# Hybrid decoder layer on eight cores: the order of the first loads, and the last norm sums and roots

## Chip, cores and metric

One Trainium2 chip, eight cores, one program; each core has 4096 of the 32768 tokens and every weight. The metric is the device time of the slowest core in microseconds (us), as the median of several executions. The cores do not exchange data; the halo of 128 tokens that a core needs is recomputed.

## The reference, cut to what matters

```python
h = h + 0.5 * swiglu(rms_norm(h, g_ffn1), w_ffn1_in, w_ffn1_out)
u = rms_norm(h, g_mix)              # then sliding-window attention and a gated convolution
h = h + concat(rms_norm(attn), rms_norm(conv)) @ w_mix_out
h = h + memory_cross_attention(rms_norm(h, g_xattn), rms_norm(mem, g_mem), w_xq, w_xkv, w_xo)
h = h + 0.5 * swiglu(rms_norm(h, g_ffn2), w_ffn2_in, w_ffn2_out)
out = rms_norm(h, g_final)          # y * rsqrt(mean(y*y) + eps) * gain
```

Width 1024, inner width 2816, x in float32, matmuls in bfloat16 with float32 sums. The change touches the first `rms_norm` of the first FFN (its input loads), the projection of the memory tokens to keys (its weights, `xk`), and the final `rms_norm`.

## The kernel before, in words

Activations lie feature by feature: 128 features on the partitions, eight such groups (kc), tokens along the row. A core's tokens are four tiles of 1024, each in two halves `s` of 512. A half is loaded in four parts `q` of two feature groups: 128 partitions x 1024 float32, 512 KB.

**Jobs and slots.** `JOBS` (line 159) lists eight FFN jobs, four of FFN 1 and four of FFN 2. `job_units(j)` writes out a job's matmul units: `g` and `u` (gate and up, eight matmuls each) for the 22 column blocks, and `o` (output, eleven matmuls each); job 0 has units `gh` and `oh` for the halo besides. One unit is one slot. `plan()` gives every other step (norm sums, attention, loads) a slot number; there are 4 slots ahead of the first unit (`PRE`) and 16 behind the last. Each engine's program walks through the slots in order and takes from each what is its own: TensorE first the slot's steps and then its unit, ScalarE and VectorE first the part that belongs to the unit of the slot before and then the steps. Semaphores tie the engines together; on an engine nothing overtakes.

**A norm.** Step `sq`: ScalarE squares a part into `sqn` (line 1056). Step `ss`: TensorE multiplies it with ones into a PSUM bank (`sums_of`, line 741, eight small matmuls), and VectorE adds it to `sm` (lines 1275, 1277). Step `root`: GpSimd takes mean, power -1/2 and a split into two bfloat16 halves (lines 1640 to 1662). Step `bc`: TensorE spreads the roots over the partitions (`spread`, line 754, eight matmuls) into a bank and ScalarE copies the bank to `rs` in SBUF (`spread_out`, line 1065). Then VectorE scales: step `xn` (`scale`, line 1289) for a layer's input, step `fin` (`final`, line 1301) for the output, two instructions for each part; `direct(ck)` names the norms whose scaling reads the bank itself, with no copy. Pool `"x"` is banks 6 and 5 in turn.

**The loads.** SyncE issues x, h and all stores. At the start these are the four parts of half 0 of x into `hF`, the gains `gcol`, the four parts of half 1, the halo `hh`; later `mst` (memory tokens) at slot 8. GpSimd issues all weights, float32 in HBM and bfloat16 in SBUF (lines 1646 to 1653), 512 KB each as landed. `tile_loads()` sorts them by a slot `gone`, and GpSimd issues a load when it comes to the first slot above `gone`, ahead of that slot's own steps (the root of half 0 is a step of slot 1). Weight tile i of the FFN ring (six places): -1, 1, 2, 3, 4, 5 for the first six; for the mix ring, when the tile under it has been read, but not over `AHEAD` = 90 slots before it is used. The first four tiles of the mix ring are the key weights `xk`; they have nothing under them and are used from slot 33 on.

**The start.** Slots 0 to 3 make the norm of half 0. Slots 4 to 7 hold the first four units and the sums of half 1: the sum of its part q stands ahead of the unit of slot 5 + q. So TensorE can't start its fifth unit (slot 8) before the last part of half 1 has come, been squared and summed. Weight tile c serves the units of column block c: tile 0 slots 4 and 5, tile 1 slots 6 and 7, tile 2 slots 8 and 9.

**The end.** Job 7 is the last. Its closing units are `o` with n = 1: half 0 (slots L-7 to L-4), half 1 (slots L-3 to L), L the last unit. VectorE adds each to `hF` (line 1261). When both groups of a part are added, at unit `last(s, q)`, its square comes at `last` + 2 and its sum at `last` + 4; half 0 has its `bc` at slot L + 1, its `fin` at L + 2 and L + 3; half 1 has its last sum and its root at L + 4, its `bc` at L + 5, its `fin` at L + 6 and L + 7. Four stores for each half follow their `fin`.

## Time and profile before

| | us |
|---|---|
| three runs | 2758.71, 2763.32, 3222.92 |
| median of them | 2763.32 |
| the profiled execution, device time | 2754.34 |
| its span, first to last instruction of the slowest core (core 3) | 2752.8 |
| spans of its cores | 2734.5 to 2752.8 |
| core 3: TensorE busy | 2641.5 (96%) |
| core 3: VectorE, ScalarE, GpSimd busy | 1542.9, 800.6, 350.4 |

The profiled execution took 2754.34 us and its span is 1.5 us less, which is what lies around the first and the last instruction. It is 9.0 us under the median of the three runs. A time in the rows is in us from the first instruction, if ns doesn't stand by it. PE is TensorE's matmuls, PEld its weight loads, DVE VectorE, ACT ScalarE, POOL GpSimd, SPq SyncE's issuing of DMAs.

### The profile page before, as it was taken

How to read it: one execution, taken by the hardware profiler on the slowest of the kernel's cores; microseconds unless marked ns; L12 is line 12 of the kernel's file. 1: busy time of each engine (PE TensorE's matmuls, PEld its weight loads, DVE VectorE, ACT ScalarE, POOL GpSimd, SP SyncE). 2: the span in 40 equal slices, each digit the busy share in tenths (PEclk: the TensorE clock that was granted, in tenths of full speed). 3: DMA queues.
4: the chain of work that ended last, by engine and by line, in shares of the span. 5: the costliest groups of instructions: out<-in, count | busy, mean ns of one | idle time of the engine just before them, and what ended most of it. 6: DMA issues, size and time to landing. Idle time of an engine off the chain costs nothing.

```text
span 2752.8 us, 46427 instructions; the slowest of 8 cores (2734.5 to 2752.8 us)
## 1 busy us (share of the span) xinstructions
PE 2641.5 (96%) x15594; PEld 1311.9 (48%) x15594; DVE 1542.9 (56%) x3250; ACT 800.6 (29%) x1784; POOL 350.4 (13%) x699
## 2 busy tenths in 40 slices
PE   4999989999999999999999999899999999999997
PEld 2554544454445445544544455445544544454443
DVE  2643467456655675566457645664477656555333
ACT  2223224233332233333322323232233422332011
POOL 1111011111110111101111111011101110111000
PEclk9999999999999999999999999999999999999998
DMA  7678877567875847777479647693765795446552
GB/s 167 114 150 155 188 133 186 120 136 163 173 181 130 171 100 192 169 161 164 96 182 229 122 100 164 159 217 90 165 121 125 192 222 116 83 113 156 116 88 77
DMA packets 159477, 405.21 MB, mean 147 GB/s; under 512 B 13840, under 2 KB 19600, under 8 KB 159248
## 3 DMA queue, kind: packets, MB, share of 16 engines
q0 software_dynamic: 68288, 235.14, 48.1%
q1 hardware_dynamic: 90960, 167.11, 19.7%
q8 instruction: 132, 2.16, 0.3%
q14 instruction: 97, 0.79, 0.1%
HBM read 548.05 MB, written 55.71 MB: 219 GB/s over the span
## 4 chain that ended last, share of the span: by engine, by line
PE 90%; DMA 4%; DVE 3%; issue 1%; ACT 0%; POOL 0%; DVEq 0%; SPq 0%; POOLq 0%; ACTq 0%
PE ps L686 42%; PE ps L678 39%; PE ps L944 4%; DMA hF<-x 2%; DMA xst<-h 1%; DMA xst<-x 1%; PE ps L741 1%; PE ps L882 1%; DVE uF L1289 1%; DMA vo<-stage 1%; PE ps L919 1%; PE ps L908 1%; PE ps L754 1%; PE ps L896 1%; DVE hF L1301 1%
## 5 line engine op out<-in xcount | busy, mean ns | idle before, releaser
L686 PE MATMUL ps<-uF,wt 128*128 128x512 bf16 x5632 | 1293.6, 381 | 15.0 <-DVE uF L1289 5.9
L686 PEld LDWEIGHTS ps<-uF,wt 128*128 128x128 bf16 x5632 | 541.1, 98 | 648.0 <-issue 40.0
L678 PE MATMUL ps<-act,wt 128*128 128x512 bf16 x2816 | 632.2, 379 | 0.0
L1043 ACT ACTIVATE sg<-ps 128x512 f32<-128x512 f32 (+1 forms) x374 | 216.0, 578 | 960.9 <-PE ps L686 865.3
L678 PEld LDWEIGHTS ps<-act,wt 128*128 128x128 bf16 x2816 | 270.1, 98 | 311.7 <-issue 3.4
L1235 DVE SCALAR_TENSOR_TENSOR sg<-sg,ps 128x512 f32<-128x512 f32 (+1 forms) x374 | 247.2, 661 | 239.0 <-ACT sg L1043 237.6
L1261 DVE SCALAR_TENSOR_TENSOR hF<-ps,hF 128x512 f32<-128x512 f32 x256 | 176.7, 690 | 281.5 <-PE ps L678 265.7
L1245 DVE TENSOR_TENSOR act<-sg,ps 128x512 bf16<-128x512 f32 x352 | 242.2, 688 | 137.2 <-PE ps L686 115.8
L678 PE MATMUL ps<-uM,wt 128*128 128x512 bf16 x1024 | 246.6, 384 | 13.4 <-DVE mx L1580 9.0
L1653 POOL DMA_DIRECT2D wt<-w_ffn_in x176 | 96.5, 553 | 666.1 <-PE ps L678 273.6
L678 PEld LDWEIGHTS ps<-uM,wt 128*128 128x128 bf16 x1024 | 96.1, 99 | 136.0 <-issue 32.4
L1056 ACT ACTIVATE sqn<-hF 128x1024 bf16<-128x1024 f32 x72 | 76.0, 1056 | 220.7 <-DVE hF L1261 174.5
L678 PE MATMUL ps<-wt,uM 128*128 128x256 bf16 (+1 forms) x1280 | 137.8, 262 | 0.0
L1653 POOL DMA_DIRECT2D wt<-w_ffn_out x96 | 51.6, 537 | 593.5 <-PE ps L686 418.4
L678 PEld LDWEIGHTS ps<-wt,uM 128*128 128x128 bf16 x1280 | 113.7, 98 | 19.9
L944 PE MATMUL ps<-mixT,wt 128*128 128x512 bf16 x512 | 120.9, 379 | 0.0
L678 PE MATMUL ps<-mixT,wt 128*128 128x512 bf16 x512 | 115.7, 379 | 0.0
L1056 ACT ACTIVATE sqn<-hM 128x1024 bf16<-128x1024 f32 x64 | 67.5, 1055 | 136.5 <-PE ps L741 59.8
L1117 ACT ACTIVATE pfour<-ps,soft 128x128 f32<-128x128 f32 x256 | 90.8, 370 | 52.0 <-DVE soft L1426 50.0
L1497 DVE TENSOR_TENSOR hM<-ps,hM 128x512 f32<-128x512 f32 x64 | 44.3, 691 | 109.5 <-PE ps L944 91.7
L1402 DVE TENSOR_REDUCE soft<-ps 128x2 f32<-128x512 f32 x64 | 44.3, 692 | 84.7 <-PE ps L678 84.7
L1289 DVE SCALAR_TENSOR_TENSOR uF<-xst,gcol,rs 128x512 bf16<-128x512 f32 x104 | 73.2, 745 | 22.5 <-DMA xst<-x 13.0
(178 smaller groups left out, 2108.7 us busy)
## 6 DMA issues: line engine op xcount, KB each, us to landing
wt<-w_ffn_in POOLq DMA_DIRECT2D x176, 512.0 KB, 9.2
wt<-w_ffn_out POOLq DMA_DIRECT2D x64, 512.0 KB, 6.8
xst<-h SPq DMA_DIRECT2D x56, 512.0 KB, 7.1
xst<-x SPq DMA_DIRECT2D x48, 512.0 KB, 7.8
hF<-x SPq DMA_DIRECT2D x32, 512.0 KB, 23.4
wt<-w_cx POOLq DMA_DIRECT2D x32, 512.0 KB, 9.5
h<-hF SPq DMA_DIRECT2D x16, 1024.0 KB, 13.6
wt<-w_mo POOLq DMA_DIRECT2D x32, 512.0 KB, 8.5
```

The lines of the kernel that those rows point to most:

```text
L678: m = e.matmul(out, lhsT=a, rhs=b, start=i == 0, stop=i == len(pairs) - 1)
L686: m = e.matmul(out, lhsT=a, rhs=b, start=i == 0, stop=i == len(pairs) - 1)
L944: m = e.matmul(ps[:, b, :], lhsT=wv[i][:, kc, r0:r0 + 128], rhs=mixT[:, part * 4 + kc, :], start=i == 0 and kc == 0, stop=i == 1 and kc == 3)
L1043: e.activation(out=t[:, 0:n], in_=ps[:, B.of(unit), 0:n], func=AF.Tanh, scale=0.5).then_inc(*act_gate.tick(("sg", unit)))
L1056: e.activation(out=sq_dst(nk, q)[:, :, :], in_=src, func=AF.Square).then_inc(*act_norm.tick(("sq", nk, q), *([("xread", nk, q)] if nk[0] = ...
L1117: m = e.activation(out=pf4[f][:, n, :], in_=ps[:, B.of(key), h2 * 256 + 128:h2 * 256 + 256], func=AF.Exp, bias=soft[i][:, 0, n:n + 1], acc ...
L1235: e.scalar_tensor_tensor(out=t[:, 0:n], in0=t[:, 0:n], scalar=1.0, in1=ps[:, B.of(gate), 0:n], op0=ALU.add, op1=ALU.mult).then_inc(*dve_ff ...
L1245: e.tensor_tensor(out=dst, in0=t[:, 0:n], in1=up, op=ALU.mult).then_inc(*dve_ffn.tick(("free", unit), ("sgread", gate), ("act", j, c, s)))
L1261: e.scalar_tensor_tensor(out=dst, in0=ps[:, B.of(unit), :], scalar=0.25, in1=dst, op0=ALU.mult, op1=ALU.add).then_inc(*dve_ffn.tick(("free ...
L1289: m = e.scalar_tensor_tensor(out=dst[:, i, :], in0=src[:, i, :], scalar=gcol[:, g:g + 1], in1=row, op0=ALU.mult, op1=ALU.mult)
L1402: e.tensor_reduce(out=t[:, 5, 0:2], in_=ps[:, B.of(key), :].rearrange("p (h n) -> p h n", h=2), axis=AX.X, op=ALU.max, negate=True).then_i ...
L1653: e.dma_start(out=t[:, :, :], in_=tile_src(key).rearrange("p (k n) -> p k n", n=t.shape[2])).then_inc(*landed.tick(("tile", key)))
```

## The change

Four edits. (1) The four `xk` tiles get `gone` = 9, 12, 15, 18, so GpSimd issues them at slots 10, 13, 16 and 19, and no longer at slot 0. (2) Weight tiles 1 to 5 of the FFN ring get 0, 0, 1, 2, 3 for 1, 2, 3, 4, 5, and the load of tile 1 waits until the fourth part of half 0 of x has landed. (3) The gains are issued behind the first part of x, not behind the fourth. (4) In job 7 squares and sums stand at `last` + 1 and `last` + 2; half 0 has its root at L - 2, its `bc` at L, its `fin` at L + 1, L + 2 and twice L + 3; half 1 has its root at L + 2, its `bc` at L + 4, its `fin` at L + 4 and L + 5; both `bc` of job 7 use banks 3 and 4, and `final` reads the bank: the two copies of ScalarE go. For the other jobs the new expressions give the slots of before.

```diff
--- before.py
+++ after.py
@@ -272,18 +272,19 @@
         last = lambda s, q: at["o", j, 1, q // 2, s, 2 * q + 1]
 
         for s in range(2):
-            sq = [last(s, q) + 2 for q in range(4)]
+            sq = [last(s, q) + (1 if j == 7 else 2) for q in range(4)]
             nk = ("H1" if st == "f1" else "F", t, s)
-            sums(nk, sq, [k + 2 for k in sq], sq[3] + 2)
+            sums(nk, sq, [k + (1 if j == 7 else 2) for k in sq], sq[3] + (1 if j == 7 else 2))
             if st == "f1":
                 for n in range(2):
                     put(last(s, 2 * n + 1) + 2, "store", j, n, s)
             else:
-                ck, k = ("FIN", t, s), sq[3] + (4 if j == 7 else 6)
-                put(k - 1 if j == 7 else k + 1, "bc", ck)
+                ck, k = ("FIN", t, s), sq[3] + 6
+                put(sq[3] + 3 if j == 7 else k + 1, "bc", ck)
                 for q in range(4):
-                    put(k + (q // 2 if j == 7 else 2 + q), "fin", ck, q)
-                    put(k + (q // 2 if j == 7 else 3 + q), "store", j, q, s)
+                    f = sq[3] + ((4, 5, 6, 6) if s == 0 else (3, 3, 4, 4))[q] if j == 7 else k + 2 + q
+                    put(f, "fin", ck, q)
+                    put(f if j == 7 else f + 1, "store", j, q, s)
         if j:
             for q in range(4):
                 for s in range(2):
@@ -580,7 +581,7 @@
     r_rs = Ring(2)
 
     def direct(ck):
-        return ck[0] in ("XH", "NH", "MEM")
+        return ck[0] in ("XH", "NH", "MEM") or ck[:2] == ("FIN", 3)
 
     for kinds in steps:
         for kind, *a in kinds:
@@ -745,7 +746,7 @@
         def spread(ck):
 
             key, nk = ("bc", ck), root_of(ck)
-            b = open_bank(key, "x")
+            b = open_bank(key, 3 + ck[2] if ck[:2] == ("FIN", 3) else "x")
             t = smb[r_sm.of(nk)]
             for s in seen.need(("halves", nk), ("consts",)):
                 e.wait_ge(*s)
@@ -1294,12 +1295,12 @@
             t, s = ck[1], ck[2]
             j = job_of("f2", t)
             row, dst = root_row(ck), pair(hF, q, s)
-            for x in seen.need(("rs", ck), ("sq", ("F", t, s), q)):
+            for x in seen.need(("bank", ("bc", ck)) if direct(ck) else ("rs", ck), ("sq", ("F", t, s), q)):
                 e.wait_ge(*x)
             for i in range(2):
                 g = GC_FIN + 2 * q + i
                 m = e.scalar_tensor_tensor(out=dst[:, i, :], in0=dst[:, i, :], scalar=gcol[:, g:g + 1], in1=row, op0=ALU.mult, op1=ALU.mult)
-                m.then_inc(*dve_norm.tick(*([("fin", j, q, s), ("rsread", ck)] if i else [])))
+                m.then_inc(*dve_norm.tick(*([("fin", j, q, s), ("rsread", ck)] if i else []), *([("free", ("bc", ck))] if direct(ck) and i and q == 3 else [])))
 
         def mscale(H, part, i):
 
@@ -1626,9 +1627,9 @@
                 t = ring.of[key]
                 gone = max([ring.of[k]["to"] for k in t["under"]], default=-1)
                 if ring is tF:
-                    gone = max(gone, (-1, 1, 2, 3, 4, 5)[t["i"]] if t["i"] < 6 else -1)
+                    gone = max(gone, (-1, 0, 0, 1, 2, 3)[t["i"]] if t["i"] < 6 else -1)
                 else:
-                    gone = max(gone, t["from"] - AHEAD)
+                    gone = max(gone, t["from"] - AHEAD, PRE + 5 + 3 * t["i"] if t["i"] < 4 else -1)
                 out.append((gone, t["from"], key, sems[t["i"] % len(sems)], t["under"]))
         return sorted(out, key=lambda t: t[:2])
 
@@ -1646,6 +1647,7 @@
 
         def load(key, landed, under):
             for s in seen.need(*[("tileread", k) for k in under],
+                               *([("hF", 0, 3, 0)] if key == (0, "in", 1) else []),
                                *([("prodst", 7), ("prodst", 6)] if key[1] == "kq" else []),
                                *([("prodst", 15), ("prodst", 14)] if key[1] == "vo" else [])):
                 e.wait_ge(*s)
@@ -1753,9 +1755,10 @@
                     e.dma_start(out=cosT[p, 0:128], in_=cos_d.ap()[0:32, 1024:1152]).then_inc(*s_csh.tick(("csh",)))
                     e.dma_start(out=sinT[p, 0:128], in_=sin_d.ap()[0:32, 1024:1152]).then_inc(*s_csh.tick(("csh",)))
 
-        for q in range(4):
+        load_hF(0, 0, 0)
+        e.dma_start(out=gcol[:, :], in_=gcol_d.ap()).then_inc(*s_const[2].tick(("gcol",)))
+        for q in range(1, 4):
             load_hF(0, q, 0)
-        e.dma_start(out=gcol[:, :], in_=gcol_d.ap()).then_inc(*s_const[2].tick(("gcol",)))
         for q in range(4):
             load_hF(0, q, 1)
         e.dma_start(out=hh[:, :, :], in_=xh_d.ap().rearrange("p (k n) -> p k n", k=KC)).then_inc(*s_hF[8].tick(("hF", 0, 8)))
```

## Rows read from the trace of the kernel before

**Rows 1.** The cores: span and mean granted TensorE clock.
```profile
core 1: 2734.5 us, clock 0.993
core 3: 2752.8 us, clock 0.990
```

**Rows 2.** The page: the chain that ended last, by engine.
```profile
PE 90%; DMA 4%; DVE 3%; issue 1%; ACT 0%; POOL 0%; DVEq 0%; SPq 0%; POOLq 0%; ACTq 0%
```

**Rows 3.** Chain of waits of core 3, 0 to 80 us: start, us, what.
```profile
5.69 41.58 DMA hF<-x
...
47.35 1.06 ACT sqn L1056
...
48.55 0.35 PE ps L741 x8
```

**Rows 4.** Timeline of core 3, 0 to 60 us: start, us, what, [idle before, releaser].
```profile
1.06 1.96 SPq L1702 DMA_DIRECT2D hF<-x  x4
...
2.31 0.54 POOL L1653 DMA_DIRECT2D wt<-w_ffn_in  x1
2.84 2.13 POOL L1653 DMA_DIRECT2D wt<-w_xk  x4
...
3.68 3.01 SPq L1702 DMA_DIRECT2D hF<-x  x4
...
23.11 1.06 ACT L1056 ACTIVATE sqn<-hF 128x1024 bf16<-128x1024 f32 x1 [6.87 <-DMA hF<-x]
...
27.52 2.78 POOL L1653 DMA_DIRECT2D wt<-w_ffn_in  x5 [0.24 <-issue]
...
30.95 1.01 PE L686 MATMUL ps<-uF,wt 128*128 128x512 bf16 x2 [2.41 <-DVE uF L1289]
...
38.55 1.89 PE L686 MATMUL ps<-uF,wt 128*128 128x512 bf16 x8
```

**Rows 5.** DMAs to landing: x half 0, x half 1, tile 0 with xk, tiles 1 to 5.
```profile
DMA to landing us min/median/max: 3.8/9.6/20.4
DMA to landing us min/median/max: 27.2/30.9/41.6
DMA to landing us min/median/max: 12.0/18.8/25.6
DMA to landing us min/median/max: 9.9/19.0/26.1
```

**Rows 6.** Core 3 by stretches: busy time and count of each engine, granted clock, DMA share, GB/s.
```profile
28.00:32.00 4.00, 1.55 (x8) 0.41 (x5) 2.61 (x4) 1.61 (x2) 3.36 (x7) 1.00 1.03 325
...
48.00:60.00 12.00, 11.26 (x52) 5.09 (x53) 5.98 (x10) 3.14 (x5) 1.61 (x4) 0.73 0.66 146
60.00:76.00 16.00, 14.87 (x91) 7.03 (x89) 9.69 (x21) 2.39 (x4) 1.12 (x4) 1.00 0.00 1
```

**Rows 7.** Timeline of core 3, 2690 to 2753 us, the end.
```profile
2722.47 0.69 DVE L1261 SCALAR_TENSOR_TENSOR hF<-ps,hF 128x512 f32<-128x512 f32 x1 [1.82 <-PE ps L678]
2723.31 1.06 ACT L1056 ACTIVATE sqn<-hF 128x1024 bf16<-128x1024 f32 x1 [3.89 <-DVE hF L1261]
...
2724.57 0.34 PE L741 MATMUL ps<-ones,sqn 128*128 128x1 bf16 x8
...
2732.37 0.69 DVE L1261 SCALAR_TENSOR_TENSOR hF<-ps,hF 128x512 f32<-128x512 f32 x1 [1.82 <-PE ps L678]
...
2739.79 0.15 DVE L1277 TENSOR_TENSOR sm<-sm,ps 128x4 f32<-128x4 f32 x1
...
2743.42 0.59 ACT L1065 COPY rs<-ps 128x512 f32<-128x512 f32 x1 [8.23 <-PE ps L754]
2744.11 5.39 DVE L1301 SCALAR_TENSOR_TENSOR hF<-hF,gcol,rs 128x512 f32<-128x512 f32 x8 [4.17 <-ACT rs L1065]
```

**Rows 8.** Chain of waits of core 3, 1400 to 1460 us.
```profile
1410.16 0.45 PE ps L754 x8
...
1415.20 14.84 DMA xst<-x
```

**Rows 9.** Core 1: timeline, then its chain in 1200 to 1600 us.
```profile
44.26 0.34 PE L741 MATMUL ps<-ones,sqn 128*128 128x1 bf16 x8 [0.91 <-ACT sqn L1056]
44.49 1.89 PE L686 MATMUL ps<-uF,wt 128*128 128x512 bf16 x8
...
1423.33 10.64 DMA xst<-h
```

**Rows 10.** Timeline of core 3: scaling with the roots in a bank.
```profile
87.21 1.65 DVE L1289 SCALAR_TENSOR_TENSOR memT<-mst,gcol,ps 128x256 bf16<-128x256 f32 x4
```

## Prediction

> **What bounds the kernel now.** I read the cores first: the slowest, core 3, spans 2752.8 us, core 1 2734.5, at the same granted clock [rows 1]. Then the page's chain: TensorE 90% of it, DMA 4% [rows 2]. With TensorE busy for 96% of the span, time can be won only where TensorE stands still, above all at the two ends. The third view, the chain of core 3 over the first 80 us, shows such a place: from 5.69 us the chain hangs for 41.58 us on one transfer, the last part of half 1 of x, then square and sum, and TensorE goes on at 48.55 [rows 3]. Units of the FFN follow without a gap worth naming, so what is won before 48.55 shifts everything behind it. The end is the fourth view [rows 7]: behind the last addition (2732.37) there is no matmul unit left, and the span runs on for 20.4 us through sums, roots, scaling and stores.
>
> **The start: what goes over the DMA engines.** SyncE issued the parts of half 0 between 1.1 and 2.6 us [rows 4]; the first took 3.8 us to land, the fourth 20.4, so it landed at 2.55 + 20.4 = 22.9. Half 1, issued from 3.7 to 5.7, landed between 3.7 + 27.2 = 30.9 and 5.7 + 41.6 = 47.3 [rows 5]. GpSimd had issued four key weight tiles at 2.84 to 4.97 [rows 4]; with tile 0 ahead of them they landed between 2.3 + 12.0 = 14.3 and 4.4 + 25.6 = 30.0, one in 3.9 us [rows 5]. Tiles 1 to 5 were issued at 27.52 and behind [rows 4] and landed between 27.5 + 9.9 = 37.4 and 29.7 + 26.1 = 55.8, one in 4.6 us [rows 5].
>
> Price of an x part with nothing beside it: the stretch 28 to 32 us, between the two sets of weights, moved 325 GB/s [rows 6]; 0.524 MB at that rate are 1.6 us; I take 1.5. Price of a weight tile: between the fourth part of half 0 (22.9) and the first of half 1 (30.9) there are 8.0 us for one x part and two tiles, (8.0 - 1.5) / 2 = 3.2 us each. Over the whole stretch the price comes out higher: 47.3 us hold eight x parts (12) and, by the landing times, eight weight tiles (tile 0, four xk, tiles 1 to 3); less 3.4 us of start (4.9 for the first landing, less 1.5) that is 32 / 8 = 4.0. I take 3.6, and 3.2 and 4.0 as ends. Beside weights an x part takes 8.0 us.
>
> **The start after the change.** The first two x parts land as before, the second at about 7.7 (it was not behind xk yet). Then parts three and four (2 x 1.5) share with tile 0 (3.6) and the gains (36 KB, under 0.3): the fourth lands at 7.7 + 3.0 + 3.6 + 0.2 = 14.5, not at 22.9. TensorE's first unit came 30.95 - 23.11 = 7.8 us behind the square of the fourth part [rows 4]; now at 22.5. This is not the gain, since the fifth unit waits for half 1. Its first part lands at 16.0. GpSimd, which waited for the fourth part, issues tiles 1 and 2 at 14.6 and 15.2, and tiles 3 to 5 behind the root at about 19; from 16 us on the weights share with half 1 again. Three x parts and five tiles: 16.0 + 3 x 1.5 + 5 x 3.6 = 38.5. By the pace of 8.0 for an x part beside weights it is 40.0, with tiles of 3.2 us 36.5. So the last part of half 1 lands at 38.5 and not at 47.3: **8.8 us** (7.3 to 10.8). In words: four xk tiles leave the stretch, but two more FFN tiles come into it ahead of the last x part, because they are asked for 13 us sooner. The net is two tiles, not four.
>
> Does TensorE still wait there? Its first unit starts at 22.5, and by [rows 4] the third started 7.6 us behind the first and units three and four take 3.8 us with sums: it would be through at about 33.5 and wait until 39.8 for the sum. The wait stays about as long as it was, so the granted clock falls again: in 48 to 60 us it was 0.73 of the full 2.4 GHz, between the levels 1.2 and 2.4 [rows 6]. On core 1 TensorE waited only 0.91 us at this place and the next eight matmuls took 1.89 us [rows 9], what they take at 2.4 GHz; if the wait of core 3 shrinks so far, the unit behind it no longer runs at half the clock, and another 1.9 us are won. I count nothing.
>
> What is held back: tile 1 is used by the third unit, now at about 30, and lands at 14.6 + 9.9 = 24.5 by the latency of before. The xk tiles come at slots 10 and 13, behind the root of half 1 (about 42), and at 16 and 19, behind the halo's root (about 57). They are used from slot 33, at about 85; 28 us hide 4 x 3.6 = 14.4. In the stretch in which they then run, 60 to 76 us before, the DMA engines moved 1 GB/s [rows 6], and the loads behind them wait for TensorE to finish reading in any case. Without this cover each tile would cost its 3.6 us. The wait of GpSimd on the fourth part holds the root of half 0, which needs that part anyway, by two issues (1.1 us); the square alone takes 1.06 us, and with the sum and two hand-overs the root is due some 2 us behind the landing, so nothing is lost. The gains are needed at the first scaling, which is 6 us behind the fourth part; behind the fourth part they would have come in time too, once xk is gone: nothing, either way under 0.3 us.
>
> **The end.** Before: the last addition runs 2732.37 to 2733.06. The sum of the last part is read at 2739.79 [rows 7], because it stands on VectorE behind all eight `fin` instructions of half 0. From there to the first `fin` of half 1 are 2744.11 - 2739.79 = 4.3 us, and ScalarE's copy (0.59) with one hand-over (0.1) is in them. The eight `fin` take 5.39, the last store 3.3 with its landing (2752.8 less 2749.5).
> Now: TensorE has the `bc` of half 0 (0.45 in the stream, [rows 8]) and one more sum (0 to 0.34 [rows 7], I take 0.2) ahead of its last unit: the last addition ends at 2733.7. Four `fin` of half 0 (4 x 0.67) stand ahead of the sum, not eight: it is read at 2736.4, and its square and matmuls (from 2733.85, 1.06 + 0.5) are done by then. Without the copy the first `fin` of half 1 comes 3.65 behind, at 2740.05: 4.05 us sooner than 2744.11. The other four `fin` of half 0 fall into the roots' time. The stores keep their distance (3.3 us from the last `fin` to the end).
> The price of the sums a slot sooner: half 0's last addition starts at 2722.47, its square ends at 2724.37, and the boundary between units, where a sum then stood, is 2724.57 [rows 7]. The sum needs 0.14 behind the square: 2724.51. It just fits; if it doesn't, TensorE's queue runs dry for a moment, six times. I take 0.1 each, 0.6 us; ends 0 and 0.34 each, 2 us. End: 4.05 - 0.6 = **3.5 us** (2 to 4.5).
>
> A rule of the Trainium skill (VectorE: DVE Perf Modes, the section on the TRN2 errata) speaks against reading the roots from the bank: it gives a VectorE instruction with a PSUM source 120 cycles of fixed time at 0.96 GHz, against 58 with SBUF sources. By that estimate the eight instructions of half 1 cost 8 x 0.065 = 0.5 us more, and the end would bring 3.0. The trace has this form: four scalings of 256 columns with the roots in a bank took 1.65 us [rows 10], hence 0.39 apart, and 256 columns more at 0.96 GHz make 0.66, against 5.39 / 8 = 0.67 from SBUF [rows 7]. The measured rows decide: nothing.
>
> **Sum.** 8.8 + 3.5 = 12.3 us. The profiled execution took 2754.34, so it would be 2742.0; off the median 2763.32 it is 2751.0. The two lie 9 us apart with nothing in the rows to choose by, so I take the middle: **2747 us**.
>
> **Rivals.**
> A, all four xk tiles come back: tiles 1 to 5 are issued late or served slowly, and half 1 has landed before them. For it: at 28 to 32 us x had the engines to itself [rows 6]. Against: GpSimd asks for tiles 1 and 2 at once. Start 4 x 3.6 = 14.4, with the end 3.5, and 1.9 if the clock holds: 18 to 20 us, 2740.
> B, TensorE or another core takes over: on core 1 the sum came at 44.26 [rows 9], 4.3 us sooner than on core 3, and if all cores land near 39 to 40 this core wins only 4.5; with the end half eaten by the sums: 3 to 8 us, 2753.
> C, slower: the transfers in the middle. At 1415.20 VectorE, and TensorE behind it, hangs 14.84 us on one load of x on core 3 [rows 8], on core 1 10.64 at about the same time [rows 9]. They are issued into full engines, and every core now comes there 9 us sooner and in another order against its neighbours. The cores differ by 18 us of span, 4 of which stem from the start; so this mechanism is worth up to 14 us on a core. If the slowest core gets one more such wait, over 12.3 us decides: 14.8 - 12.3 = 2.5 us slower than before, 2761.
> D, the change does not do what it says: the sums at the end stall TensorE by the full 2 us and the start is held by something in the HBM that all cores share, so that only the rate counts (all at 200 GB/s); then two tiles less are 2 x 0.524 / 0.2 = 5 us: 7 us in all, 2752.
>
> **Chances.** Forecast (gain 9 to 16) 0.58; A 0.13; B 0.13; C 0.06; D 0.10. Its own spread is 2742 to 2751; A and a low execution reach down to 2734, B, D and a high one up to 2760. Range 2735 to 2760. Two per cent, 55 us, is about what a measurement of this kernel can tell from no change. No case reaches that on either side: within 2% 0.97, faster by more 0.01, slower by more 0.02 (C several times over).
>
> **What would show it.** In the changed kernel's profile: the square of the fourth part of half 0 at 13 to 16 us, that of half 1's last part at 36.5 to 40 and TensorE waiting on it for some 6 us; tiles 1 and 2 issued at about 14.6, xk at about 42 and 57, and the first key unit not waiting for a weight. At the end the sum of the last part 3 us or more ahead of its old distance to the last addition (7.4 us before, 2.7 after), no copy by ScalarE, and 16 us from the last addition's start to the end in place of 20.4. The prediction is wrong if half 1 lands by 34 or behind 43, if a key unit waits, or if the sums open gaps over 0.3 us between the last units.

## The result, and the profile after

The changed kernel took 2747.4 us (median) where the kernel before, beside it on the same chip, took 2763.3: a ratio of **0.9951, 95% interval 0.9935 to 0.9966**. Measured once more it was 0.9955 [0.9942, 0.9968]. In some executions of either kernel the cores of one die or of both run up to 18% longer at a lower granted clock; these stand in the two medians (without them 2745.4 and 2759.0), but in no ratio and in no mean below. The gain is clear of the noise, but within 2%, and the 2747.4 us lie 0.4 us from the 2747 forecast. The terms behind that number are another matter: start and end brought more than forecast, and the middle took some of it back.

The slowest core of the profiled execution is now core 0 (2745.42 us with what lies around its span). The cores, then the chain of waits of core 0 over the first 60 us, which answers to [rows 3]:

```profile
core 0: 2743.9 us, clock 0.989
...
core 2: 2720.5 us, clock 0.994
```

```profile
3.03 13.28 DMA hF<-x
16.45 1.06 ACT sqn L1057
...
23.40 4.73 DVE uF L1290 x7
...
29.48 3.44 PE ps L687 x8
```

The chain hangs on a transfer for 13.28 us, where it was 41.58, and the transfer is now the fourth part of half 0. No part of half 1 stands in the chain any more. The timeline of core 0 says why, against [rows 4]; below it the windows (busy PE, PEld, DVE, ACT, POOL, granted clock, DMA share, GB/s):

```profile
2.05 4.60 SPq L1704 DMA_DIRECT2D hF<-x  x7
2.31 0.54 POOL L1655 DMA_DIRECT2D wt<-w_ffn_in  x1
...
16.45 1.06 ACT L1057 ACTIVATE sqn<-hF 128x1024 bf16<-128x1024 f32 x1 [0.86 <-DMA hF<-x]
16.85 1.06 POOL L1655 DMA_DIRECT2D wt<-w_ffn_in  x2 [13.99 <-DMA hF<-x]
...
20.86 1.71 POOL L1655 DMA_DIRECT2D wt<-w_ffn_in  x3 [0.24 <-issue]
...
24.30 1.01 PE L687 MATMUL ps<-uF,wt 128*128 128x512 bf16 x2 [2.41 <-DVE uF L1290]
...
29.34 3.57 PE L687 MATMUL ps<-uF,wt 128*128 128x512 bf16 x8
...
35.57 1.05 ACT L1057 ACTIVATE sqn<-hF 128x1024 bf16<-128x1024 f32 x1
...
36.77 0.34 PE L742 MATMUL ps<-ones,sqn 128*128 128x1 bf16 x8
37.00 1.89 PE L687 MATMUL ps<-uF,wt 128*128 128x512 bf16 x8
```

```profile
40.00:48.00 8.00, 7.05 (x38) 3.25 (x38) 6.30 (x10) 2.13 (x3) 1.19 (x2) 1.00 1.00 169
48.00:60.00 12.00, 10.85 (x58) 4.80 (x58) 7.75 (x18) 1.79 (x3) 2.30 (x6) 1.00 0.45 68
```

The square of half 1's last part (35.57) has no releaser in brackets: its data was there, and ScalarE came to it when its turn came in the order of the units. TensorE goes from the fourth unit to the sum (36.77) and the fifth unit without a stop; the six microseconds of waiting are gone. With them the fall of the clock has gone: 48 to 60 us show 1.00, the level of 2.4 GHz, where [rows 6] has 0.73, and the fifth unit takes 1.89 us. On core 3 before, behind 6.2 us in which TensorE stood still, it took nearly twice that:

```profile
48.78 3.57 PE L686 MATMUL ps<-uF,wt 128*128 128x512 bf16 x8
```

The landings of the x parts, halves 0 and 1 together:

```profile
DMA to landing us min/median/max: 3.8/13.8/20.5
```

The last part of half 1, issued at 5.7, landed 20.5 us later, at 26.2; forecast was 38.5. What carried the engines in the meantime shows in the DMA queues of core 0 over 16.8 to 20.6 us, from the request for tiles 1 and 2 to that for tiles 3 to 5, and then over 20.6 to 26.2 us (q1 is SyncE's queue, q0 GpSimd's):

```profile
DMA packets 659, 1.27 MB, mean 335 GB/s; under 512 B 39, under 2 KB 39, under 8 KB 659
...
q1 hardware_dynamic: 659, 1.27, 102.2%
...
q0 software_dynamic: 147, 0.56, 57.8%
q1 hardware_dynamic: 252, 0.74, 46.0%
```

Tiles 1 and 2 had been asked for at 16.85, and through these 3.8 us not one of their packets ran; the first ran at 21.05, 4.2 us behind the request. Until then x had the engines alone, in the first stretch at 335 GB/s, and 1.27 MB of it went through. When the tiles did begin, one x part was left. The tiles landed at 26.8 and 32.9, the first 10.0 us behind its request, the latency that tile 1 had before (9.9, [rows 5]).

The end, core 0's timeline from a closing sum among the last units to the last scaling, against [rows 7]:

```profile
2705.30 0.34 PE L742 MATMUL ps<-ones,sqn 128*128 128x1 bf16 x8
2705.50 4.91 PE L679 MATMUL ps<-act,wt 128*128 128x512 bf16 x22
...
2728.38 0.69 DVE L1262 SCALAR_TENSOR_TENSOR hF<-ps,hF 128x512 f32<-128x512 f32 x1 [2.24 <-PE ps L679]
2728.99 2.71 DVE L1302 SCALAR_TENSOR_TENSOR hF<-hF,gcol,ps 128x512 f32<-128x512 f32 x4
...
2731.62 0.15 DVE L1278 TENSOR_TENSOR sm<-sm,ps 128x4 f32<-128x4 f32 x1
2731.69 2.72 DVE L1302 SCALAR_TENSOR_TENSOR hF<-hF,gcol,ps 128x512 f32<-128x512 f32 x4
2731.93 0.19 POOL L1641 TENSOR_SCALAR sm<-sm 128x4 f32<-128x4 f32 x1 [8.56 <-DVE sm L1278]
2732.27 1.01 POOL L1645 TENSOR_TENSOR sm<-sm,mhalf 128x4 f32<-128x4 f32 x1
...
2734.09 1.01 PE L755 MATMUL ps<-cbf,smb 128*128 128x128 bf16 x8 [3.33 <-POOL smb L1664]
2735.21 5.36 DVE L1302 SCALAR_TENSOR_TENSOR hF<-hF,gcol,ps 128x512 f32<-128x512 f32 x8 [0.81 <-PE ps L755]
```

The sum is read 2731.62 - 2728.38 = 3.24 us behind the last addition's start (before 7.43), the first scaling of half 1 comes 3.59 behind it (before 4.32), the eight take 5.36 (before 5.39), and from the last addition to the end it is 15.5 us (before 20.4). The sums among the last units open no gap: matmuls follow at 2705.50 as before, and the twelve last additions span 27.76 us where they spanned 27.32.

Landmarks, each the mean of the eight cores of the profiled execution, and in the last column the mean span of the eight cores over all executions that entered the ratios (number in brackets, several chips together; before, the mean of one chip differs from that of another by up to 1.7 us; the standard error is 0.3 us for the kernel before, 0.6 to 1.2 for those with 7 to 10 executions, 0.9 for the one with 5, 1.7 for tile0_behind with its 9):

```
                 first   sum of half 1's  first store  end, this   mean span, all
                 unit    last part        of h         execution   executions
before           31.3    47.0             310.3        2744.0      2745.6 (53)
changed          24.0    36.0             299.0        2731.3      2734.9 (9)
changed, again   24.2    36.0             299.4        2735.2      (among the 9)
start_only       24.0    35.9             299.4        2736.4      2738.1 (8)
xk_only          24.0    35.9             299.9        2737.0      2737.2 (9)
tiles_only       31.5    54.5             317.9        2753.8      2752.7 (5)
gains_late       23.7    35.6             298.6        2733.0
end_only         31.5    46.7             310.0        2738.8      2740.4 (10)
tile0_behind     20.8    35.4             298.3        2732.7      2732.9 (9)
tiles_free       30.4    42.4             305.6        2743.4      2743.4 (1)
x_first          21.0    33.2             296.5        2735.6      2731.1 (7)
x_first, again   21.0    32.8             296.3        2729.7      (among the 7)
```

So the start brought 310.3 - 299.0 = 11.3 us and the end 4.5 (47.8 to 43.3, from the first of the last twelve additions to the end). Together 15.8; the mean span fell by 10.7. About 5 us were given back between the first store and the last units.

### The profile page after: what moved, and what is told of

It is laid out like the page before. It is cut to its first block, busy times and chain, and to the rows that moved or that the text cites. A ratio compares the mean times of both kernels' runs of the same rounds, so it can differ in the third digit from the quotient of the medians.

```text
span 2743.9 us, 46422 instructions; the slowest of 8 cores (2720.5 to 2743.9 us)
## 1 busy us (share of the span) xinstructions
PE 2647.2 (96%) x15594; PEld 1314.1 (48%) x15594; DVE 1542.9 (56%) x3250; ACT 798.9 (29%) x1782; POOL 350.1 (13%) x699
## 4 chain that ended last, share of the span: by engine, by line
PE 90%; DMA 4%; DVE 3%; issue 2%; ACT 0%; POOL 0%; DVEq 0%; SPq 0%; POOLq 0%; ACTq 0%
PE ps L687 42%; PE ps L679 39%; PE ps L945 4%; DMA xst<-x 2%; DMA xst<-h 1%; DVE uF L1290 1%; PE ps L742 1%; PE ps L883 1%; DMA vo<-stage 1%; PE ps L920 1%; PE ps L909 1%; PE ps L755 1%; PE ps L897 1%; DMA hF<-x 0%; DVE hF L1302 0%
## 5 line engine op out<-in xcount | busy, mean ns | idle before, releaser
L679 PEld LDWEIGHTS ps<-wt,uM 128*128 128x128 bf16 x1280 | 113.7, 98 | 19.9
```

The lines of the kernel that those rows point to most:

```text
L679: m = e.matmul(out, lhsT=a, rhs=b, start=i == 0, stop=i == len(pairs) - 1)
```

## The experiments

**Start alone and end alone.** start_only is the kernel before with the edits to the tiles, the wait and the gains, end_only that with the edits to sums, `bc`, `fin` and bank.

```diff
# start_only, against the kernel before
-                    gone = max(gone, (-1, 1, 2, 3, 4, 5)[t["i"]] if t["i"] < 6 else -1)
+                    gone = max(gone, (-1, 0, 0, 1, 2, 3)[t["i"]] if t["i"] < 6 else -1)
-                    gone = max(gone, t["from"] - AHEAD)
+                    gone = max(gone, t["from"] - AHEAD, PRE + 5 + 3 * t["i"] if t["i"] < 4 else -1)
+                               *([("hF", 0, 3, 0)] if key == (0, "in", 1) else []),
...
# end_only, against the kernel before
-            sq = [last(s, q) + 2 for q in range(4)]
+            sq = [last(s, q) + (1 if j == 7 else 2) for q in range(4)]
-        return ck[0] in ("XH", "NH", "MEM")
+        return ck[0] in ("XH", "NH", "MEM") or ck[:2] == ("FIN", 3)
...
```

> Edits 1 to 3, the end of before. Theory (the parts add up; the start brings 11.3 us in the first stored tile and the middle gives some 3 back): the sum of half 1's last part at 36 us on the mean of the cores (before 47.0), mean span 2736 (before 2744.0), ratio 0.9970. Rival (the start's gain is given back altogether in the middle, only the end counts): ratio 0.999 to 1.000, mean span over 2741.

> Edit 4 with the start of before. Theory: the start as before (sum of the last part at 47 us), from the first store of the output to the end of the span some 12.9 us in place of 16.9 on every core, 4.3 us won, ratio 0.9985. Rival (the sums a slot sooner stall TensorE between the last units): the closing units 0.3 us or more apart at each of six sums and under 2.5 us won.

Measured: start_only 0.9977 [0.9950, 1.0004], end_only 0.9983 [0.9971, 0.9996] of before. By the mean spans they are worth 7.5 and 5.2 us, 12.7 together, against 10.7 (standard error 0.7) for the whole change: no interplay of the two shows within what the executions scatter. start_only has the whole change's first 300 us, end_only its last 43.3, and the first store of end_only stands where it stood before. end_only's gain arrives in full; of start_only's 10.9 us at the first store 7.5 arrive.

**Which edit of the start does it.** xk_only keeps nothing of the change but the floor that sends the four xk tiles to later slots; tiles_only has the earlier tiles 1 to 5 and the wait, with xk where it was.

```diff
# xk_only, against the kernel before
-                    gone = max(gone, t["from"] - AHEAD)
+                    gone = max(gone, t["from"] - AHEAD, PRE + 5 + 3 * t["i"] if t["i"] < 4 else -1)
# tiles_only, against the kernel before
-                    gone = max(gone, (-1, 1, 2, 3, 4, 5)[t["i"]] if t["i"] < 6 else -1)
+                    gone = max(gone, (-1, 0, 0, 1, 2, 3)[t["i"]] if t["i"] < 6 else -1)
+                               *([("hF", 0, 3, 0)] if key == (0, "in", 1) else []),
```

> Edit 1 alone: the key weights at slots 10 to 19, tiles 1 to 5 still behind the root of half 0. Theory (xk was what held x; half 1 lands before the other weights take a share): fourth part of half 0 at 15 to 16.5 us, half 1 landed by 22 to 27, the sum of its last part at 36 to 37, because the chain behind half 0 sets it. Then the third unit waits for tile 1: issued at 20.9 and landed 10 us later, 31, against a need at 33: no wait. The start brings 10 to 11 us, as in the whole change. Rival (the prediction on record: weights share with half 1 as soon as they are asked for): half 1 lands at 37 to 38 and the sum of its last part is at 38 to 40.

> Edit 2 alone: tiles 1 and 2 asked for when the fourth part has landed, xk at slot 0 as before. Theory: xk still holds half 0, the fourth part at 23 us; the request comes 3 us sooner than before and goes behind xk in the same queue, so tile 1 lands at about 34 and half 1 is no sooner than before: sum of its last part at 47 to 52, no gain or up to 4 us lost. Rival (the sooner weights are what brings the start's gain): sum of the last part at 40 or less.

Measured: xk_only 0.9972 [0.9960, 0.9984] with the whole change's start but for 0.9 us at the first store (24.0, 35.9, 299.9); tiles_only 1.0024 [1.0006, 1.0041], 7.1 us longer in the mean span. So the start is in the main the one edit to xk. In xk_only half 1 had landed by 23.5 (core 4), tiles 1 to 5 were asked for at 21.0 and behind. In tiles_only, core 2, the same earlier request is harmful:

```profile
24.63 1.06 POOL L1654 DMA_DIRECT2D wt<-w_ffn_in  x2 [19.66 <-DMA hF<-x]
...
52.23 1.06 ACT L1056 ACTIVATE sqn<-hF 128x1024 bf16<-128x1024 f32 x1 [1.03 <-DMA hF<-x]
```

The last xk tile landed at 30.5 there, tile 1 right behind it at 34.0, and the last part of half 1 only at 52. The DMA queues tell the difference to the kernel before: core 3 before over 27.52 to 29.7 us and over 29.7 to 31.4, then tiles_only, core 2, over 29 to 32:

```profile
q1 hardware_dynamic: 272, 0.52, 66.7%
q0 software_dynamic: 46, 0.13, 33.6%
...
q1 hardware_dynamic: 313, 0.60, 102.3%
...
q0 software_dynamic: 107, 0.41, 76.6%
q1 hardware_dynamic: 145, 0.28, 29.9%
```

In both kernels the tiles were asked for while xk still ran. Before, at 27.52, xk was through some 2 us later, the first tile packets came about 4 us behind the request, and in between x had the engines alone: the first two parts of half 1 landed at 30.8 and 32.3 in the mean of the cores. In tiles_only, asked for at 24.63, the 4 us were over before xk was through; x had no such stretch, and these parts landed at 34.5 and 42.2. So the pause belongs to the request, whether the queue is empty or not, and it is worth something to x only as far as no earlier weights run in it. By this the same edit has two effects.

**Do early weights cost x at all?** tiles_free is the changed kernel with tiles 1 and 2 right behind tile 0 and without the wait.

```diff
-                    gone = max(gone, (-1, 0, 0, 1, 2, 3)[t["i"]] if t["i"] < 6 else -1)
+                    gone = max(gone, (-1, -1, -1, 1, 2, 3)[t["i"]] if t["i"] < 6 else -1)
-                               *([("hF", 0, 3, 0)] if key == (0, "in", 1) else []),
```

> The changed kernel, with tiles 1 and 2 of the first FFN asked for at once behind tile 0, with no wait for x; the xk tiles stay late. It puts weights beside x from the start. Theory (each tile in the queue beside x takes its 3.2 to 4.0 us from x, and only these): two tiles move the fourth part of half 0 from 16.3 us to 20 to 24, and half 1's last part from 26.2 to 30 or more, since tiles 1 and 2 are through by then and tiles 3 to 5 follow. Rival (the two tiles only go ahead of what follows, and x keeps its pace): the fourth part stays at 16 to 17.

Core 6 of it:

```profile
2.32 1.60 POOL L1654 DMA_DIRECT2D wt<-w_ffn_in  x3
...
22.45 1.06 ACT L1057 ACTIVATE sqn<-hF 128x1024 bf16<-128x1024 f32 x1 [2.44 <-DMA hF<-x]
```

In the mean of the eight cores the fourth part came at 22.4 in place of 16.1, the last of half 1 at 29.3 in place of 26.5 (a little under the 30 expected), and the first unit 6.4 us later. Two tiles are 6.3 us, 3.2 each: a tile that does share costs x what the prediction took as its low end. The size was about right; whether the tiles share at all was not.

**The order of the gains.** gains_late puts their transfer behind all four parts of half 0, as before.

```diff
-        load_hF(0, 0, 0)
-        e.dma_start(out=gcol[:, :], in_=gcol_d.ap()).then_inc(*s_const[2].tick(("gcol",)))
-        for q in range(1, 4):
+        for q in range(4):
             load_hF(0, q, 0)
+        e.dma_start(out=gcol[:, :], in_=gcol_d.ap()).then_inc(*s_const[2].tick(("gcol",)))
```

> The whole change, but the gains behind the fourth part of x. Theory: they land some 2 us behind the fourth part, 17 to 19 us, and the first scaling needs them at 22.7: nothing changes, first unit at 24.0 on the mean of the cores, plus or minus 0.5. Rival (128 small rows among the weights are slow): the first scaling waits for them and the first unit comes at 25 or later.

Measured: first unit 23.7 with the gains behind, 24.0 with them ahead; sum 35.6 against 36.0. The move is worth nothing, or 0.3 us against it.

**The end, one part at a time.** copy_kept is the changed kernel with ScalarE's copy of the roots for half 0 and half 1; sums_late has the sums at their old slots.

```diff
# copy_kept, against the changed kernel
-        return ck[0] in ("XH", "NH", "MEM") or ck[:2] == ("FIN", 3)
+        return ck[0] in ("XH", "NH", "MEM")
-            b = open_bank(key, 3 + ck[2] if ck[:2] == ("FIN", 3) else "x")
+            b = open_bank(key, "x")
# sums_late, against the changed kernel
-            sq = [last(s, q) + (1 if j == 7 else 2) for q in range(4)]
+            sq = [last(s, q) + 2 for q in range(4)]
-                    f = sq[3] + ((4, 5, 6, 6) if s == 0 else (3, 3, 4, 4))[q] if j == 7 else k + 2 + q
+                    f = sq[3] + (4 + q // 2) if j == 7 else k + 2 + q
...
```

> The whole change, but ScalarE copies the roots to SBUF as before and the bank comes from pool x. Theory: the copy and its hand-overs, 0.7 us, stand once between the last roots and the last eight scalings: the end from the last addition's start is 16.2 us long in place of 15.5. Rival (the copy stands ahead of the last square on ScalarE as well, as it did before): 0.3 us more, 16.5.

> The whole change, but squares and sums at last + 2 and last + 4 as before, scaling from the bank. Theory: the last sum is read behind eight scalings again, only the copy is saved: the end from the last addition's start is 20.4 - 0.7 = 19.7 us long. Rival (reading the bank brings more than the copy, by shorter instructions): eight scalings under 5.2 us and an end under 19.4.

Measured, on all cores within 0.1 us, from the start of the last addition: 

```
               last addition  sum read to   8 fin   last addition  12 last additions
               to sum read    first fin             to end         to end
before         7.43           4.32          5.39    20.4           47.8
changed        3.24           3.59          5.36    15.5           43.3
copy_kept      3.25           5.19          5.39    17.2           45.0
sums_late      6.66           3.59          5.36    19.0           46.3
```

The sooner sums and scalings are worth 46.3 - 43.3 = 3.0 us, the bank 45.0 - 43.3 = 1.7, together about the 4.5 of the whole. Neither kernel ended as expected. sums_late was expected at 19.7 (rival: under 19.4 by shorter scalings) and took 19.0, although its eight scalings are no shorter than the change's: the copy of half 0 stood in the chain as well, so that the last sum is read 7.43 - 6.66 = 0.77 us sooner. copy_kept was expected at 16.2 (rival 16.5) and took 17.2. The copy itself is 0.58 with a hand-over of 0.1. The other microsecond stands in GpSimd's rows of copy_kept, core 6:

```profile
2728.52 2.73 DVE L1302 SCALAR_TENSOR_TENSOR hF<-hF,gcol,rs 128x512 f32<-128x512 f32 x4
2728.76 0.55 POOL L1641 TENSOR_SCALAR sm<-sm 128x4 f32<-128x4 f32 x1 [8.58 <-DVE sm L1278]
2729.47 1.33 POOL L1645 TENSOR_TENSOR sm<-sm,mhalf 128x4 f32<-128x4 f32 x1
2730.93 0.37 POOL L1661 CAST smb<-sm 128x4 bf16<-128x4 f32 x1
2731.45 0.20 POOL L1664 TENSOR_TENSOR smb<-sm,smb 128x4 bf16<-128x4 f32 x1
```

The first three took 0.19, 1.01 and 0.19 in the changed kernel (above). From the sum's read to the end of the fourth it is 3.20 us here (2728.45 to 2731.65) and 2.32 there (2731.62 to 2733.94). In both, four `fin` of half 0 run on VectorE at that moment (2728.52 here, 2731.69 there). In copy_kept they read x and the roots from SBUF, in the changed kernel the roots from the bank, and only the first kind slows GpSimd. The Trainium skill (Advanced Engine Details and Errata, the section GPSIMD Details) says that GpSimd shares a read and a write interface with VectorE and conflicts with VectorE instructions that have two SBUF inputs; these rows agree, at 0.9 us for a root.

**A shorter start.** Two kernels make use of what the trace shows. tile0_behind lets tile 0 wait for the second x part:

```diff
                                *([("hF", 0, 3, 0)] if key == (0, "in", 1) else []),
+                               *([("hF", 0, 1, 0)] if key == (0, "in", 0) else []),
```

> The whole change, and weight tile 0 asked for only when the second part of half 0 has landed. Theory (what holds half 0 now is tile 0 beside it, 3.6 us): the second part lands at 7 to 8, the fourth at 12 to 13.5 in place of 16.3, tile 0 at 17 to 18 in time for the first unit, the first unit at 20 to 21 in place of 24.0, the whole 3 us faster than the change (ratio to before 0.9940). Rival (a weight tile takes 10 us from request to landing whatever is beside it): tile 0 lands at 18 or later, about when the first scaling is done, and part of the 3 us goes into a wait of the first unit; first unit at 21.5 to 24.

Measured: 0.9968 [0.9930, 1.0005], not the 0.9940 expected. On core 4, tile 0, asked for at 9.6, landed at 19.9, x had the engines alone until the fourth part (12.5), and in the mean of the cores the first unit started at 20.8, 3.3 us sooner. But the sum of half 1's last part moved by 0.6 only, to 35.4: tiles 1 and 2, asked for at 13.0, followed on tile 0 before half 1 was through, its last part landed at 33.7, and the fifth unit waited for it. x_first removes that: tiles 1 to 5 go back behind the root of half 0.

```diff
# x_first, against the changed kernel
-                    gone = max(gone, (-1, 0, 0, 1, 2, 3)[t["i"]] if t["i"] < 6 else -1)
+                    gone = max(gone, (-1, 1, 2, 3, 4, 5)[t["i"]] if t["i"] < 6 else -1)
-                               *([("hF", 0, 3, 0)] if key == (0, "in", 1) else []),
+                               *([("hF", 0, 1, 0)] if key == (0, "in", 0) else []),
```

> The changed kernel with tile 0 of the first FFN asked for behind the second part of half 0, and tiles 1 to 5 behind the root of half 0, as in the kernel before; the xk tiles stay late. Theory (x and weights share the DMA engines only once a weight tile has been under way for some 4 us or more, and what is asked for late enough leaves x alone): the fourth part of half 0 lands near 12.5 us, half 1 between 14.5 and 21 apart from what tile 0 takes of it, tiles 1 to 5 from about 27 on; the first unit starts at 20.8, the sum of half 1's last part stands at 31.5 to 32.5 in place of 36.0, mean of the cores, since no transfer holds the fifth unit. The time is then 3 to 4 us under that of the changed kernel as far as the middle does not give it back, and 15 us under before if it does not. Rival (the gain is given back whole in the middle, as the loads of the later phases wait for one another whatever the start): the sum moves, and the mean span stays within 1 us of the 2731.3 of the changed kernel. Second rival (tile 1 comes too late): the third unit waits for its weights from 28.5 us on, and the sum stands behind 34.

Measured: 0.9942 [0.9923, 0.9961]. First unit 21.0, sum 33.2, 2.8 us ahead of the change, and 0.7 to 1.7 behind the 31.5 to 32.5 expected; on some cores TensorE now waits a little for tiles. Core 1 in its second measurement:

```profile
9.61 0.53 POOL L1655 DMA_DIRECT2D wt<-w_ffn_in  x1 [7.29 <-DMA hF<-x]
...
17.18 2.77 POOL L1655 DMA_DIRECT2D wt<-w_ffn_in  x5 [0.24 <-issue]
...
20.61 1.01 PE L687 MATMUL ps<-uF,wt 128*128 128x512 bf16 x2 [2.41 <-DVE uF L1290]
...
33.39 1.89 PE L687 MATMUL ps<-uF,wt 128*128 128x512 bf16 x8 [0.44 <-DMA wt<-w_ffn_in]
```

In that first profile the gain of the start had gone by the end (2735.6 against 2731.3), so both kernels ran once more, side by side.

> The changed kernel as it is, once more, beside the next one on the same chip. It measures how far two executions of one program differ in the middle. Theory (the middle gives back some of the sooner start by where the cores' loads meet one another, and that repeats): first unit 24.0, sum 36.0, first store of h 299 and the end of all cores 2731 to 2733 in the mean, each as before within 1 us up to the first store; from the first store to the end 2432 to 2433 us, within 1.5 of the 2432.3 of its first profile. Rival (the middle is chance, other in each execution): first store as before, the way from there to the end off by over 3 us.

> The kernel with tile 0 behind the second part of x and tiles 1 to 5 behind the root of half 0, once more, on the same chip as the changed kernel. Theory (its start is 2.7 us shorter than that of the change, and the middle's answer is chance): first unit 21.0, sum 33.2, first store 296.5 as in its first profile; the way from the first store to the end is not again 2439.1 us but nearer to 2433 to 2436; timed, it lies 1 to 4 us under the changed kernel, which five rounds can just not tell apart. Rival (the middle gives the gain back by rule): again 2438 to 2440 from the first store to the end, mean end 2734 to 2737, and the time the changed kernel's or above.

Measured: the changed kernel 0.9955 [0.9942, 0.9968], x_first 0.9942 [0.9925, 0.9959]. The first 300 us repeat within 0.4 us. The way from the first store to the end does not: 2432.3 and then 2435.8 us for one program, 2439.1 and then 2433.4 for the other. Between two executions of one program the middle differed by 3.5 and by 5.7 us, in the mean of eight cores; one profile can't price it. Over all executions x_first is at 2731.1 and the changed kernel at 2734.9, 3.8 us apart with a standard error of 1.0; the intervals of the two ratios overlap. It is the better of the two by the mean span, and by the time of the slowest core that isn't settled.

## Why the prediction was right, and where it was wrong

- **The time** was right: 2747 forecast, 2747.4 measured, well within the range. That it came so near is luck, twice. The terms cancel: 8.8 + 3.5 = 12.3 forecast; 11.3 + 4.5 - 5.1 = 10.7 in the mean of the cores. And the base was a middle with nothing to choose by: 2742.0 forecast from the profiled execution, which took 2745.4, and 2751.0 from the median, which is 2747.4, so each was some 3.5 us off, to opposite sides.
- **The start, the step that failed: "from 16 us on the weights share with half 1 again".** They did not until 21.05, and then half 1 lacked one part. It landed at 26.2, not at 38.5 and under the 34 that the prediction itself named as a sign of being wrong. The term of 8.8 us rested on this step; measured are 11.0 us at the sum and 11.3 at the first store. "The net is two tiles, not four" falls with it, and rival A's mechanism, tiles 1 to 5 served too late to hold half 1, is what happened, for three of its four parts. The forecast of TensorE waiting for 6 us fell too: it waits nowhere at this place. From there on the start is bounded by the first unit, 24.0 us, and the work between it and the fifth.
- **Rival A's prices** were too high for another reason: with half 1 out of the way the chain is the fourth part, root, scaling and four units, and that gave 11.0 us at the sum of half 1's last part (47.0 to 36.0 in the mean), not 14.4. The clock's 1.9 us came back on core 0 (the fifth unit at 1.89), but the second unit took 3.57 where it took 2.51 on core 3 before. That isn't the change's doing: the second unit takes 2.4 to 3.6 us on the cores of either kernel, and why isn't known.
- **The evidence was in the trace before the change.** The prediction read 325 GB/s in 28 to 32 us as a rate of x with nothing beside it [rows 6]. It did not ask why nothing was beside it, although five tiles had been asked for at 27.52 [rows 4]. The queues of core 3 over 29 to 31.4 us in the kernel before, where the eight packets of q0 are the last of xk:

```profile
q1 hardware_dynamic: 441, 0.85, 99.9%
q0 software_dynamic: 8, 0.01, 1.9%
```

- **The fourth part of half 0** landed at 16.3 (16.1 in the mean of the cores), forecast 14.5. The price of a tile (3.6) isn't the cause: with tile 0 out of the way the fourth part lands at 12.8 in the mean (tile0_behind), 3.3 sooner. An x part with nothing beside it took longer there than the 1.5 taken, 9.2 to 12.8 for two, 1.8 each. The second part landed at 10.9 in the mean, not at 7.7, but most of that costs nothing: with the gains behind it lands at 8.1 and the fourth at 15.7 (gains_late). The first unit came 7.9 us behind the square, as forecast from before (7.8).
- **xk** came behind the roots of half 1 and halo at 40.2 and 53.8 (forecast 42 and 57) and landed by 64.5 us. TensorE has no wait for a weight tile in the first 110 us, the key units (from 81.7) included. Held back, it costs nothing, as forecast.
- **Gains**: nothing or 0.3 us lost, about as forecast.
- **The end** gave 4.5, forecast 3.5. Behind the last addition the chain was right to 0.2 us in each step (sum read 2.7 behind the last addition's end by forecast, so 3.4 behind its start: 3.24 measured; the first `fin` 3.65 behind the sum by forecast, 3.59 measured). The mis-sized term is the price of the sums a slot sooner with half 0's `bc`: 0.6 in six stalls and 0.65 ahead of the last unit were taken, and the additions spread by 27.76 - 27.32 = 0.44 us in all. No gap over 0.3 us opened.
- **The roots from the bank**: 5.36 us against 5.39, so 0.67 a scaling as the rows said. The 0.5 us that the prediction estimated from the Trainium skill (VectorE: DVE Perf Modes, the section on the TRN2 errata) are not there. What the prediction missed is that this form frees GpSimd: of the 1.7 us that the bank is worth, 0.9 are that.
- **Rival C**, the loads in the middle, comes nearest to what the middle did, at a smaller price. It was written as one wait of 14.8 us on the slowest core; the runs show some 2 to 5 us given back in the mean, and that these loads do it isn't shown. Each kernel with the start sooner gives some back over all its executions (xk_only 10.4 at the first store to 8.4 at the end, start_only 10.9 to 7.5, the change 15.8 to 10.7, tile0_behind 16.5 to 12.7, x_first 18.4 to 14.5, with the end's 4.5 added to the last three), and those whose start isn't sooner don't (end_only 4.5 at its end, 5.2 by the mean span; tiles_only 7.6 lost at the first store, 7.1 at the end). In the chain the time on the loads `xst<-x` and `xst<-h` moves the same way: 41.7 us in the mean of the cores before and 39.8 in end_only, 48 to 66 in all kernels with a sooner start. One of them in the changed kernel, core 0, then that core's queues over 688 to 692 us, and over 55.8 to 60 us, where weights run alone:

```profile
685.41 16.16 DMA xst<-x
...
q0 software_dynamic: 117, 0.41, 80.6%
q1 hardware_dynamic: 57, 0.10, 9.4%
...
DMA packets 147, 0.58 MB, mean 138 GB/s; under 512 B 8, under 2 KB 8, under 8 KB 146
...
q0 software_dynamic: 146, 0.57, 93.4%
```

  In 688 to 692 us the engines of that core are 0.90 busy and move 129 GB/s, under half of the 325 in [rows 6]. That is no sign of something that the cores share: weights alone move 138 GB/s, counted as they land, with the engines 0.95 busy, and here four fifths of the engines' time are theirs. Beside this load run weights, as beside half 1 before the change; four weight tiles had been asked for at 678.9 to 683.2. Whether the cores also hold one another is not shown; no run here moved one core against its neighbour. And tiles_only, with 51.4 us on these loads, gave nothing back, so the time on the loads alone doesn't decide it. What of the 5 us is a rule and what the executions' own scatter stays open; the standard error of each of these differences is 0.7 to 1.2 us.

## What to carry to other kernels

A transfer that a stage waits for is slowed only by what is running beside it, so before a term "shares with" enters a sum, read from the trace when the other queue's first packet ran, not when it was asked for. Here a tile had its first packet 4 us behind its request; where no earlier weights ran in that time, x had the engines alone, and the tile landed 10 us behind the request. So ask for weights that much ahead of their use and no sooner, and move those that are used late out from in front. And a gain at the start of a long kernel of eight cores isn't the gain at its end: compare landmarks for the part, and the mean span over many executions for the whole.

## What the runs showed of the hardware

- A weight tile of 512 KB asked for by GpSimd has its first packets about 4 us later when SyncE's queue is full: request 16.85, none until 21.05 (changed kernel); 9.61, none until 13.5 (x_first, again). The same holds with earlier weights in GpSimd's queue: 27.52, and none of the tile's until 31.4 (before). With SyncE's queue empty it was half of that: request 53.84, none until 55.8, landed 8.1 us behind it (xk in the changed kernel, core 0). The Trainium skill (DMA: Bandwidth & Descriptors, Latency and other measured facts) gives about 1 us to the first byte on this path; here the measurement decides. Behind weights that run for those 4 us no pause shows (tiles_only).
- From its first packets on, a queue of tiles takes the larger share of the engines' time: 63% against 42% for x and the halo over 21.1 to 26.2 us (changed kernel, core 0). A tile that runs beside x takes 3.2 to 3.3 us from it (tiles_free, tile0_behind).
- Small GpSimd instructions take 0.55, 1.33 and 0.37 us in place of 0.19, 1.01 and 0.19 beside a VectorE instruction with two SBUF tensors, and nothing extra beside the same instruction with one of the two in a bank. Reading from the bank costs VectorE nothing (0.67 us each way), so it is worth more than the copy that it saves.
- One program's way through its middle differed by 3.5 us between two executions (the changed kernel) and by 5.7 (x_first), in the mean of eight cores, while its first 300 us repeat within 0.4 us.
